# Recurrent layer: first halves of two outputs among the last gate products, and the late tokens' scale and shift on two engines

## The chip, the cores and the metric

The kernel runs on one core of a Trainium2 chip. The metric is the device time of one execution in microseconds (us), the median of several runs; lower is better. All data is float32.

## The reference, cut to what matters

A trunk of two layers over 512 latent tokens with 256 context tokens as a prefix. Layer 0 mixes with gated MLP and attention. Layer 1 mixes with a bidirectional recurrent block, whose code follows; after each mixer every token looks up experts (`peer_ffn`) by a product-key search. The change lies in `mixer_rglru`.

```python
h = modulate(rmsnorm(x, norm1_g[layer]), sh1, sc1)      # modulate: h * (1 + scale) + shift
y, yc = mixer_rglru(h, hc, ...)
x = x + g1 * y
x = x + g2 * peer_ffn(...)

def rglru_coeffs(xr, wa, ba, wx, bx, lam):
    b, n, _ = xr.shape
    xb = xr.reshape(b, n, N_RNN_BLOCKS, RNN_BLOCK)
    r = jax.nn.sigmoid(jnp.einsum('bnhi,hij->bnhj', xb, wa).reshape(b, n, D_RNN) + ba)
    i = jax.nn.sigmoid(jnp.einsum('bnhi,hij->bnhj', xb, wx).reshape(b, n, D_RNN) + bx)
    log_a = -RG_C * r.astype(jnp.float32) * jax.nn.softplus(-lam.astype(jnp.float32))
    u = jnp.sqrt(-jnp.expm1(2.0 * log_a)) * (i * xr).astype(jnp.float32)
    return jnp.exp(log_a), u

def mixer_rglru(h, hc, w_in, conv_w, conv_b, wa, ba, wx, bx, lam, w_out, need_ctx):
    z = h @ w_in
    gate, xr = z[..., :D_RNN], z[..., D_RNN:]
    xr = centred_dwconv(xr, conv_w, conv_b)
    ...
    for d in range(2):
        rev = d == 1
        ...
        al, ul = rglru_coeffs(xr, wa[d], ba[d], wx[d], bx[d], lam[d])
        a_pre, h_seq = lax.associative_scan(linear_combine, (al, ul), reverse=rev, axis=1)
        lat_states.append(h_seq + a_pre * h_end[:, None, :])
    y_rec = (lat_states[0] + lat_states[1]).astype(h.dtype)
    y = (jax.nn.gelu(gate) * y_rec) @ w_out
```

D_RNN is 1280, in ten blocks of 128 channels; the model width is 1024.

## The kernel before

The program is a row of stages, each with one block of code for every engine: modulation, the mixer of layer 0, experts of layer 0, the recurrent mixer of layer 1 (`mixer_rg_stage`), experts of layer 1. A stage begins when all engines have left the one before. Within a stage the order on each engine is the written one, and semaphores join the engines. Context tokens and the first latent tokens of the recurrent layer were projected earlier, during layer 0's expert stage; two tiles of 128 "late" tokens (`LTILES` = 2, `LATE` = 256 tokens) are left for the recurrent stage.

The recurrent stage in order:

- ScalarE sums squares of the two late tiles of `X` (L1804) and takes the root (L1808); VectorE scales the rows into `xs` (L1854). PE transposes each tile in eight pieces of 128x128 into the PSUM banks `TR` (L1747), which are banks 0 to 3 of `ps`. ScalarE applies scale and shift by channel and writes `hT`, eight operations a tile, through the helper `shift` (L844). In the profile `hT` goes by the name `early_hTn`.
- `project` (L1739) makes one block of 128 channels by 256 late tokens from eight products, with weights in a ring of four (`early_space` in the profile), into one of the two banks of `psG`; ScalarE copies it out (L1794) and counts `mm_free`. Five blocks come first. The table `follows` puts the other fifteen behind the gate products of units 0 to 14.
- A unit u is a block and a direction. There are four groups of five: blocks 0 to 4 forward, 0 to 4 backward, 5 to 9 forward, 5 to 9 backward. PE makes two gate products for a unit (L1759, 128x512 each) into six banks of `ps` in turn, and waits for `ri_taken` when they are full. ScalarE makes two sigmoids from them (L1828, L1832, each counts `ri_taken`) and a tanh (L1836). After five units come their five exponentials (L1843) and five roots (L1846), with table loads between. The GeLUs of five gate blocks (L1799) stand ahead of each of the last two groups.
- VectorE convolves blocks (L832, L835), multiplies a unit's input (L1866), and scans a unit: L1874 needs the exponential, L1877 the root, then the scan itself (L1880 forward, L1882 backward). For a backward unit L1888 adds the directions and L1890 multiplies by the gate and counts `y_done`; so the fifth count comes with unit 9 and the tenth with unit 19.
- The output: eight sets n = 0 to 7 (two halves of 512 columns, four tiles of tokens), each a sum of ten products k = 0 to 9 (L1772), one for each gated block. Those of n below 4 wait for `y_done` k + 1. First come the first halves (k below 5) of sets 0 to 3, then the second halves of 0 to 3, then sets 4 to 7 whole. The banks are 0 to 3 of `ps`, used twice. VectorE multiplies each finished set by a gain (L1911) and adds it to `X` (L1913).
- Sync issues the transfers. When the last projection is done it issues a gain row (L1726) and the first half of the output weights, 2560 KB (L1727, counted by `wout_in[0]`), into the place where the ring was. When all gate products are done it issues the second half (L1729) into the place of the gate weights.

In float32 each product of the code appears in the profile as two rows of PE.

Of the kernel before, what the change touches and what calls it, by code (L numbers as in the profile page):

```python
# [18 lines left out]
ALU = mybir.AluOpType  # L19
# [5 lines left out]
P = 128  # L25
TILE = 64
D = 1024
DC = D // P
# [1617 lines left out]
def mixer_rg_stage(nc, io, mod_dram, X, ident, eps, early, cl, cl2, rows, rows_in):  # L1646
# [6 lines left out]
    NBG = 5  # L1653
    RING = 4
    with ExitStack() as ctx:
        m = Pool(nc, ctx, "rg")
        LTILES = NT - ETILES
        LATE = LTILES * P
        XC, raw, G = early.raw[:, :, 0:SEQ], early.raw, early.G
        ba, bx = early.ba, early.bx  # L1660
        wg = m.sb("wg", [P, 4 * RB * P])
        wg_v = wg[:].rearrange("p (b a n) -> p b a n", a=4, b=RB)
        hT = early.hTn[:].rearrange("p b c t -> p (b c t)").rearrange("p (c t) -> p c t", c=DC)
# [18 lines left out]
        JOBS = 6  # L1682
        ps, psG = m.ps("ps", [P, JOBS, 512]), m.ps("psG", [P, 2, 512])
        TR = ps[:, 0:4, :].rearrange("p (a b) c -> p a (b c)", b=2)
        out_banks = [ps[:, n, :] for n in range(4)]
        w_in = [m.sem(f"w_in{r}") for r in range(RING)]
        wg_in = m.sem("wg_in")
        wout_in = [m.sem(f"wout_in{h}") for h in range(2)]
# [16 lines left out]
        follows = {}  # L1705
# [6 lines left out]
        with nc.Block() as block:  # L1712
# [18 lines left out]
            @block.tensor  # L1731
            def _(pe):
                def project(kind, b):
                    n = turn_of[kind, b]
                    pe.wait_ge(w_in[n % RING], 16 * (n // RING + 1))
                    if n >= 2:
                        pe.wait_ge(mm_free, n - 1)
                    for k in range(DC):
                        ins = nc.tensor.matmul(  # L1739
                            psG[:, n % 2, 0:LATE], W[:, n % RING, k, :], hT[:, k, :], start=(k == 0), stop=(k == DC - 1)  # L1740
                        )
                    ins.then_inc(block_done, 1)

                for t in range(LTILES):
                    pe.wait_ge(xs_ready, t + 1)
                    for c in range(DC):
                        ins = nc.tensor.transpose(TR[:, t, c * P : (c + 1) * P], xs[:, t, c * P : (c + 1) * P], ident[:])  # L1747
                    ins.then_inc(tr_ready, 1)
                pe.wait_ge(hT_ready, LTILES)
                for kind, b in first:  # L1750
                    project(kind, b)
                pe.wait_ge(wg_in, 16)
                for u, (b, d) in enumerate(units):
                    pe.wait_ge(conv_done, b + 1)
                    for k in range(2):
                        job = 2 * u + k
                        if job >= JOBS:
                            pe.wait_ge(ri_taken, job - JOBS + 1)
                        nc.tensor.matmul(  # L1759
                            ps[:, job % JOBS, :], wg_v[:, b, 2 * k + d, :], XC[:, b, :], start=True, stop=True  # L1760
                        ).then_inc(ri_ready, 1)
                    if u in follows:
                        project(*follows[u])
                pe.wait_ge(ri_taken, 2 * len(units))
                pe.wait_ge(mm_free, len(blocks))

                def output(n, k0, k1):
                    h, t = n // LT, n % LT
                    for k in range(k0, k1):
                        if n < 4:  # L1770
                            pe.wait_ge(y_done, k + 1)
                        ins = nc.tensor.matmul(  # L1772
                            out_banks[n % 4], G[:, k, t * P : (t + 1) * P], W_half[h][:, k, :],
                            start=(k == 0), stop=(k == RB - 1),
                        )
                    return ins

                pe.wait_ge(wout_in[0], 16)
                for n in range(4):
                    output(n, 0, NBG)  # L1780
                for n in range(2 * LT):
                    if n == LT:
                        pe.wait_ge(wout_in[1], 16)
                    if n >= 4:
                        pe.wait_ge(x_done, n - 3)
                    output(n, NBG if n < 4 else 0, RB).then_inc(out_ready, 1)

            @block.scalar
            def _(act):
# [18 lines left out]
                nc.scalar.activation(  # L1808
                    ss[:, LTILES:], ss[:, 0:LTILES], ACT.Sqrt, bias=eps[:, 0:1], scale=1.0 / D
                ).then_inc(std_ready, 1)  # L1810
                for t in range(LTILES):
                    act.wait_ge(tr_ready, t + 1)
                    for c in range(DC):
                        ins = early.shift(nc, act, hT[:, c, t * P : (t + 1) * P], TR[:, t, c * P : (c + 1) * P], 1, c)
                    ins.then_inc(hT_ready, 1)
                for kind, b in first:
                    take(kind, b)
                for g0 in range(0, len(units), NBG):
# [30 lines left out]
            def _(dve):  # L1849
# [3 lines left out]
                for t in range(LTILES):  # L1853
                    nc.vector.tensor_scalar(  # L1854
                        xs[:, t, :], X[:, ETILES + t, :], ss[:, LTILES + t : LTILES + t + 1], None, ALU.mult
                    ).then_inc(xs_ready, 1)
                def convolve(b):
                    dve.wait_ge(mm_free, turn_of["x", b] + 1)
                    early.convolve(nc, st, raw[:, b, :], SEQ, b, conv, conv_done)
                    dve.wait_ge(conv_done, b + 1)  # L1860
# [174 lines left out]
```

## Time and profile before

| | us |
|---|---|
| three runs | 4052.79, 4047.55, 4050.48 |
| median | 4050.48 |
| profiled execution, its own time | 4054.9 |
| its span, first to last instruction | 4053.1 |
| PE busy in the span (matmul) | 2780.4 |
| VectorE busy | 2599.9 |
| ScalarE busy | 1288.9 |
| GpSimd busy | 1508.7 |
| mean DMA rate | 364 GB/s |

The span is that of one execution taken by the hardware profiler. The two expert stages fill most of it, with the DMA engines at nine tenths or more; the recurrent stage is the gap in the DMA row between them, from about 2489 to 2709 us. Times in the rows below are microseconds from the start of the span. The granted clock of PE is a share of 2.4 GHz: 1.00 is 2.4 GHz and 0.50 is 1.2 GHz. An engine's busy time counts its instructions; what an engine waited for is inferred from semaphore events.

### The profile page before, as it was taken

The page shows a single profiled execution, that of the slowest core. Times are in us where ns is not written, and L with a number is a line of the kernel's source. Part 1 is how long each engine was busy: PE and PEld are TensorE (multiplying, and loading weights), DVE is VectorE, ACT ScalarE, POOL GpSimd, SP SyncE. Part 2 cuts the span into 40 slices and gives each one's busy share as a digit, 9 for nine tenths or more (in the row PEclk, how much of TensorE's full clock was granted, in tenths as well). Part 3 has the DMA queues.
Part 4 walks back from the last instruction along what each step waited for, and adds up shares of the span by engine and source line. Part 5 has one row for each costly group of instructions (what it writes and reads, how often), then busy time and mean ns, then how long its engine had stood idle before and what let it go on. Part 6 is the DMA issues. An engine that isn't in the chain of part 4 may idle for free. (4 is left out here: it accounts for less than half of the span.)

```text
span 4053.1 us, 45648 instructions
## 1 busy us (share of the span) xinstructions
PE 2780.4 (69%) x15856; PEld 1155.5 (29%) x15856; DVE 2599.9 (64%) x5962; ACT 1288.9 (32%) x4067; POOL 1508.7 (37%) x1284
## 2 busy tenths in 40 slices
PE   2998796767566666666678866876666666665554
PEld 0565332323222222223222323543322222221111
DVE  1155467787667676768756644647887667666444
ACT  1122124433222232232436522713333222222222
POOL 0000134454444444444444441004454444444443
PEclk7998898898888788788899987987888788878777
DMA  8116599999999999999999996329999999999998
GB/s 338 72 64 214 193 400 414 416 407 417 421 418 419 416 410 421 420 410 413 421 420 388 413 421 264 121 104 411 415 418 406 419 419 411 419 417 417 419 419 343
DMA packets 219927, 1475.91 MB, mean 364 GB/s; under 512 B 29136, under 2 KB 29392, under 8 KB 51760
## 3 DMA queue, kind: packets, MB, share of 16 engines
q0 software_dynamic: 184320, 1342.26, 80.3%
q1 hardware_dynamic: 35376, 130.73, 8.5%
q8 instruction: 125, 2.05, 0.2%
q14 instruction: 106, 0.87, 0.1%
HBM read 1470.70 MB, written 2.20 MB: 363 GB/s over the span
## 5 line engine op out<-in xcount | busy, mean ns | idle before, releaser
L1068 POOL DMA_INDIRECT peer_UV<-in_peer_uv,peer_experts x1280 | 1508.5, 1179 | 2513.6 <-PE peer_psY L1632 1650.9
L1632 PE MATMUL peer_psY<-peer_UV,peer_diag 64*64 64x512 f32 x10240 | 1648.7, 765 | 1101.1 <-ACT peer_diag L1131 1066.2
L1464 DVE CUSTOM_DVE_ANT_0 peer_UV<-peer_UV,early_h 128x1024 f32<-128x1024 f32 x768 | 937.6, 1223 | 567.0 <-DMA peer_UV<-in_peer_uv,peer_experts 565.6
L1632 PEld LDWEIGHTS peer_psY<-peer_UV,peer_diag 64*64 64x64 f32 x10240 | 381.9, 157 | 2170.3 <-ACT peer_diag L1131 1709.4
L1464 DVE CUSTOM_DVE_ANT_0 peer_UV<-peer_UV,peer_h 128x1024 f32<-128x1024 f32 x512 | 625.8, 1224 | 404.7 <-DMA peer_UV<-in_peer_uv,peer_experts 403.4
L1113 ACT ACTIVATE peer_act_out<-peer_dots 128x2 f32<-128x2 f32 x640 | 130.3, 204 | 2013.1 <-DVE peer_dots L1464 2012.7
L1131 ACT ACTIVATE peer_diag<-all_fold,peer_wgt 128x64 f32<-128x64 f32 x1280 | 375.3, 340 | 21.5
L1121 ACT ACTIVATE peer_wgt<-peer_act_out,peer_gate 128x1 f32<-128x1 f32 x1280 | 307.1, 287 | 22.0
L1528 PEld LDWEIGHTS peer_psq<-early_hTn,early_space 128*128 128x128 f32 x1536 | 184.8, 200 | 54.9 <-issue 51.7
L1528 PE MATMUL peer_psq<-early_hTn,early_space 128*128 128x128 f32 x1536 | 193.5, 286 | 1.2 <-ACT early_hTn L1093 1.2
L1585 PE MATMUL peer_psA<-early_space,early_EW 128*128 128x512 f32 (+1 forms) x320 | 141.8, 547 | 0.0
L1528 PEld LDWEIGHTS peer_psq<-peer_hT,peer_wq 128*128 128x128 f32 x1024 | 126.9, 205 | 38.4 <-issue 36.1
L1528 PE MATMUL peer_psq<-peer_hT,peer_wq 128*128 128x128 f32 x1024 | 132.9, 292 | 1.2 <-ACT peer_hT L1093 1.2
L634 PE MATMUL ab_MM<-ab_hT,early_space 128*128 128x384 f32 x320 | 110.0, 502 | 2.3 <-ACT ab_hT L270 2.3
L1464 DVE DVE_READ_ACCUMULATOR2_ANT peer_dots<- 128x1 f32 x1280 | 104.9, 82 | 0.0
L1585 PEld LDWEIGHTS peer_psA<-early_space,early_EW 128*128 128x128 f32 x320 | 52.9, 196 | 105.9 <-issue 103.7
L1739 PE MATMUL rg_psG<-early_hTn,early_space 128*128 128x256 f32 x320 | 77.4, 400 | 8.0 <-ACT early_hTn L844 4.1
L1102 ACT COPY peer_qT<-peer_psq 128x256 f32<-128x256 f32 x80 | 29.7, 371 | 151.6 <-PE peer_psq L1528 151.6
L634 PEld LDWEIGHTS ab_MM<-ab_hT,early_space 128*128 128x128 f32 x320 | 62.8, 197 | 46.9 <-issue 4.1
L1113 ACT ACT_TABLE_LOAD x55 | 70.6, 1283 | 3.6 <-DVE peer_dots L1464 2.6
L1739 PEld LDWEIGHTS rg_psG<-early_hTn,early_space 128*128 128x128 f32 x320 | 64.5, 202 | 25.2 <-issue 11.7
L225 PE MATMUL mod_acc<-mod_W,all_sT 128*2 128x512 f32 x192 | 27.7, 741 | 50.6 <-DMA mod_W<-in_mod_wT 50.6
(250 smaller groups left out, 2366.2 us busy)
## 6 DMA issues: line engine op xcount, KB each, us to landing
mod_W<-in_mod_wT SPq DMA_DIRECT2D x12, 2048.0 KB, 23.5
early_space<-in_mod_wT SPq DMA_DIRECT2D x48, 512.0 KB, 6.0
peer_UV<-in_peer_uv,peer_experts POOLq DMA_INDIRECT x1280, 11.1
early_EW<-in_rg_w_inT SPq DMA_DIRECT2D x20, 512.0 KB, 7.9
early_space<-in_rg_w_inT SPq DMA_DIRECT2D x20, 512.0 KB, 3.4
early_space<-in_ab_w_in SPq DMA_DIRECT2D x2, 4096.0 KB, 23.0
early_space<-in_peer_wqT SPq DMA_DIRECT2D x8, 1024.0 KB, 11.9
peer_wq<-in_peer_wqT SPq DMA_DIRECT2D x8, 1024.0 KB, 13.7
```

The lines of the kernel that those rows point to most:

```text
L225: ins = nc.tensor.matmul(acc[held(c), t % 2, :], sT[:, :, k], W[:, t % 2, c, k, :], start=(k == 0), stop=(k == DC - 1),)
L634: ins = nc.tensor.matmul(out, W[:, c, c0 : c0 + P], hT[:, c, h * HT : (h + 1) * HT], start=(c == 0), stop=(c == DC - 1))
L1068: pool.indirect_dma_start(UV[:, g % RING, :], None, uv_tab, bass.IndirectOffsetOnAxis(ap=experts[:, j % 2, s : s + 1], axis=0)).then_inc(u ...
L1102: nc.scalar.copy(qT[:, c % 2, :, :], psq[:, c % 2, :, :]).then_inc(q_copied, 1)
L1113: st.then(nc.scalar.activation(act_out[:, a : a + 2], dots[:, a : a + 2], ACT.Gelu_apprx_tanh))
L1121: nc.scalar.activation(wgt[:, a + i : a + i + 1], act_out[:, a + i : a + i + 1], ACT.Copy, scale=gate[:, j % 2, hd, k : k + 1],)
L1131: nc.scalar.activation(diag[:, g % DIAGS, :], fold[:], ACT.Copy, scale=wgt[:, a + i : a + i + 1]).then_inc(diag_ready, 1)
L1464: nc.vector.tensor_tensor_reduce(UV[:, r, 0:D], UV[:, r, 0:D], h[:, j % 2, :], 1.0, 0.0, ALU.mult, ALU.add, dots[:, g % DOTS : g % DOTS + ...
L1528: ins = nc.tensor.matmul(psq[:, c % 2, s, :], wq[:, hd, k, s * P : (s + 1) * P], hT[:, j % 2, k, :], start=(k == 0), stop=(k == DC - 1),)
L1585: ins = nc.tensor.matmul(psA[:, n % 2, 0 : a1 - a0], EW[:, n % 2, c, :], early.hT[:, c, a0:a1], start=(c == 0), stop=(c == DC - 1),)
L1632: ins = nc.tensor.matmul(psY[held, i, :], diag[rows, g % DIAGS, :], UV[rows, g % RING, D + PART * c : D + PART * c + PART], start=(hd == 0 ...
L1739: ins = nc.tensor.matmul(psG[:, n % 2, 0:LATE], W[:, n % RING, k, :], hT[:, k, :], start=(k == 0), stop=(k == DC - 1))
```

## The change

Two edits, both in `mixer_rg_stage`.

The first: ScalarE applies scale and shift to the first late tile only. The second tile's eight operations are on VectorE as multiply and add by channel from PSUM, in its program behind the scaling of `xs` and ahead of the first convolution, and wait for the second tile's transposes.

The second: sets 0 and 1 of the output have their sums in the two banks of `psG`, sets 2 and 3 in banks 0 and 1 of `ps` (and sets 4 to 7 likewise). The first half of set 0 stands behind the gate products of unit 16 and ahead of those of unit 17, the first half of set 1 between units 18 and 19. Each waits for all the projections to be copied, for the first half of the output weights and, as before, for `y_done`. The function `output` moves ahead of the loop over units and is not altered.

```diff
-        out_banks = [ps[:, n, :] for n in range(4)]
+        out_banks = [psG[:, 0, :], psG[:, 1, :], ps[:, 0, :], ps[:, 1, :]]
...
                     if u in follows:
                         project(*follows[u])
+                    if u in (3 * NBG + 1, 3 * NBG + 3):
+                        pe.wait_ge(mm_free, len(blocks))
+                        pe.wait_ge(wout_in[0], 16)
+                        output((u - 3 * NBG) // 2, 0, NBG)
                 pe.wait_ge(ri_taken, 2 * len(units))
-                pe.wait_ge(mm_free, len(blocks))
...
-                pe.wait_ge(wout_in[0], 16)
-                for n in range(4):
+
+                for n in range(2, 4):
                     output(n, 0, NBG)
...
-                for t in range(LTILES):
-                    act.wait_ge(tr_ready, t + 1)
-                    for c in range(DC):
-                        ins = early.shift(nc, act, hT[:, c, t * P : (t + 1) * P], TR[:, t, c * P : (c + 1) * P], 1, c)
-                    ins.then_inc(hT_ready, 1)
+                act.wait_ge(tr_ready, 1)
+                for c in range(DC):
+                    ins = early.shift(nc, act, hT[:, c, 0:P], TR[:, 0, c * P : (c + 1) * P], 1, c)
+                ins.then_inc(hT_ready, 1)
...
+                dve.wait_ge(tr_ready, LTILES)
+                for c in range(DC):
+                    ins = nc.vector.tensor_scalar(
+                        hT[:, c, P : 2 * P], TR[:, 1, c * P : (c + 1) * P], early.scol[:, 1, c : c + 1],
+                        early.bcol[:, 1, c : c + 1], ALU.mult, ALU.add,
+                    )
+                ins.then_inc(hT_ready, 1)
```

The order on PE from the gate products of unit 13 to the end of the stage, before. The number behind x counts products of the code.

```order
L1759 MATMUL rg_ps<-early_space,rg_wg 128x512 x2
L1739 MATMUL rg_psG<-early_hTn,early_space 128x256 x8
L1759 MATMUL rg_ps<-early_space,rg_wg 128x512 x10
L1772 MATMUL rg_ps<-early_space 128x512 x40
L1772 MATMUL rg_ps<-rg_wg,early_space 128x512 x40
```

The last gate products (ten: units 15 to 19) stand in one row, and all output products come behind them.

The same stretch of PE in the changed kernel, where the gate products are L1771 and the output products L1759.

```order
L1771 MATMUL rg_ps<-early_space,rg_wg 128x512 x2
L1739 MATMUL rg_psG<-early_hTn,early_space 128x256 x8
L1771 MATMUL rg_ps<-early_space,rg_wg 128x512 x4
L1759 MATMUL rg_psG<-early_space 128x512 x5
L1771 MATMUL rg_ps<-early_space,rg_wg 128x512 x4
L1759 MATMUL rg_psG<-early_space 128x512 x5
L1771 MATMUL rg_ps<-early_space,rg_wg 128x512 x2
L1759 MATMUL rg_ps<-early_space 128x512 x10
L1759 MATMUL rg_psG<-early_space 128x512 x10
L1759 MATMUL rg_ps<-early_space 128x512 x10
L1759 MATMUL rg_psG<-rg_wg,early_space 128x512 x20
L1759 MATMUL rg_ps<-rg_wg,early_space 128x512 x20
```

The ten gate products are now 4, 4 and 2, with five output products in each of the two gaps; ten first-half products instead of twenty follow the last.

The start of the stage on ScalarE, before and then changed.

```order
L1808 ACTIVATE rg_ss<-rg_ss,all_eps 128x2
L844 ACTIVATE early_hTn<-rg_ps,early_bcol,early_scol 128x128 x16
L1794 COPY early_space<-rg_psG 128x256 x5
L1828 ACT_TABLE_LOAD
L1828 ACTIVATE early_space<-rg_ps,early_ba 128x512
```

```order
L1811 ACTIVATE rg_ss<-rg_ss,all_eps 128x2
L844 ACTIVATE early_hTn<-rg_ps,early_bcol,early_scol 128x128 x8
L1797 COPY early_space<-rg_psG 128x256 x5
L1830 ACT_TABLE_LOAD
L1830 ACTIVATE early_space<-rg_ps,early_ba 128x512
```

And the start of the stage on VectorE in the changed kernel.

```order
L1856 TENSOR_SCALAR rg_big<-all_X,rg_ss 128x1024 x2
L1861 TENSOR_SCALAR early_hTn<-rg_ps,early_scol,early_bcol 128x128 x8
L832 TENSOR_SCALAR early_h<-early_space,early_cw,early_cb 128x512
L835 SCALAR_TENSOR_TENSOR early_h<-early_space,early_cw,early_h 128x512 x2
L835 SCALAR_TENSOR_TENSOR early_space<-early_space,early_cw,early_h 128x512
```

Eight of ScalarE's sixteen operations (L844) have gone to VectorE (L1861), between the scaling and the first convolution.

## Rows read from the trace of the kernel before

**Rows 1.** Windows: us of the stretch, busy us by engine, granted clock, DMA share, GB/s.
```profile
2600.00:2700.00 100.00, 85.10 (x195) 38.64 (x194) 54.00 (x70) 32.77 (x51) 0.00 (x0) 0.90 0.15 58
...
3000.00:4053.00 1053.00, 639.72 (x3960) 211.22 (x3952) 669.72 (x1469) 296.71 (x1093) 473.78 (x405) 0.79 0.99 409
```

**Rows 2.** Timeline (start, us, engine, line, operation, [idle before]), stage start, PE and ScalarE.
```profile
2494.55 3.67 PE L1747 MATMUL rg_ps<-all_ident,rg_big 128*128 128x128 f32 x16 [10.54 <-DVE rg_big L1854]
2496.55 5.71 ACT L844 ACTIVATE early_hTn<-rg_ps,early_bcol,early_scol 128x128 f32<-128x128 f32 x16 [3.05 <-PE rg_ps L1747]
...
2502.31 20.07 PE L1739 MATMUL rg_psG<-early_hTn,early_space 128*128 128x256 f32 x80 [4.09 <-ACT early_hTn L844]
```

**Rows 3.** Timeline, ScalarE, units 15, 17, 19, and the last five roots.
```profile
2620.42 0.69 ACT L1828 ACTIVATE rg_big<-rg_ps,early_ba 128x512 f32<-128x512 f32 x1
...
2623.94 0.70 ACT L1828 ACTIVATE rg_big<-rg_ps,early_ba 128x512 f32<-128x512 f32 x1
...
2628.01 0.73 ACT L1832 ACTIVATE rg_big<-rg_ps,early_bx 128x512 f32<-128x512 f32 x1
...
2635.16 2.71 ACT L1846 ACTIVATE rg_big<-rg_big 128x512 f32<-128x512 f32 x5
```

**Rows 4.** Timeline, PE, gate products (L1759) and output products (L1772).
```profile
2607.07 5.31 PE L1759 MATMUL rg_ps<-early_space,rg_wg 128*128 128x512 f32 x12
...
2621.25 6.50 PE L1759 MATMUL rg_ps<-early_space,rg_wg 128*128 128x512 f32 x8 [8.86 <-ACT rg_big L1828]
...
2628.80 20.01 PE L1772 MATMUL rg_ps<-early_space 128*128 128x512 f32 x46 [1.05 <-ACT rg_big L1832]
...
2651.77 2.07 PE L1772 MATMUL rg_ps<-early_space 128*128 128x512 f32 x2 [2.96 <-DVE early_space L1890]
...
2655.87 16.58 PE L1772 MATMUL rg_ps<-early_space 128*128 128x512 f32 x32 [2.02 <-DVE early_space L1890]
```

**Rows 5.** Timeline, VectorE, unit 15's steps ahead of its scan.
```profile
2635.24 0.68 DVE L1874 SCALAR_TENSOR_TENSOR rg_big<-rg_big 128x512 f32<-128x512 f32 x1
...
2635.96 0.69 DVE L1877 TENSOR_TENSOR rg_big<-rg_big 128x512 f32<-128x512 f32 x1
```

**Rows 6.** Groups by form (busy us, mean ns of one), 128x128 from PSUM.
```profile
L552 DVE SCALAR_TENSOR_TENSOR ab_t<-ab_MM,ab_gcol,early_hTn 128x128 f32<-128x128 f32 x24 | 6.8, 345 | 0.2
...
L603 DVE COPY early_h<-ab_MM 128x128 f32<-128x128 f32 x8 | 2.3, 291 | 9.0 <-PE ab_MM L724 9.0
...
L844 ACT ACTIVATE early_hTn<-rg_ps,early_bcol,early_scol 128x128 f32<-128x128 f32 x16 | 5.7, 498 | 3.0 <-PE rg_ps L1747 3.0
```

**Rows 7.** Timeline, PE, projections: one in the beat, one after a wait.
```profile
2529.11 3.62 PE L1739 MATMUL rg_psG<-early_hTn,early_space 128*128 128x256 f32 x16
...
2590.25 6.64 PE L1739 MATMUL rg_psG<-early_hTn,early_space 128*128 128x256 f32 x16 [3.41 <-ACT early_space L1794]
```

**Rows 8.** Output weights: their issues, the windows at their ends, and the second's landing.
```profile
2607.95 0.33 SPq L1727 DMA_DIRECT2D early_space<-in_rg_w_outT  x1
2627.78 0.33 SPq L1729 DMA_DIRECT2D rg_wg<-in_rg_w_outT  x1
...
2617.00:2618.00 1.00, 0.00 (x0) 0.00 (x0) 0.00 (x0) 0.99 (x3) 0.00 (x0) 0.50 0.10 41
...
2636.00:2637.00 1.00, 1.00 (x3) 0.38 (x2) 0.96 (x2) 1.00 (x3) 0.00 (x0) 1.00 0.05 20
...
DMA to landing us min/median/max: 9.3/9.3/9.3
```

**Rows 9.** Windows, columns as in rows 1: the clock where it rises.
```profile
2504.00:2506.00 2.00, 2.00 (x6) 1.55 (x6) 0.00 (x0) 0.00 (x0) 0.00 (x0) 0.50 0.02 8
...
2596.00:2598.00 2.00, 2.00 (x7) 1.22 (x6) 1.94 (x2) 0.58 (x2) 0.00 (x0) 0.94 0.00 0
...
2625.00:2627.00 2.00, 2.00 (x4) 0.81 (x3) 1.93 (x5) 2.00 (x5) 0.00 (x0) 0.51 0.01 4
...
2661.00:2662.00 1.00, 1.00 (x4) 0.40 (x3) 0.00 (x0) 0.00 (x0) 0.00 (x0) 0.96 0.00 0
```

More of the change, by code:

```diff
@@ L1752, in _, with output @@
                 pe.wait_ge(wg_in, 16)
+                def output(n, k0, k1):
+                    h, t = n // LT, n % LT
+                    for k in range(k0, k1):
+                        if n < 4:
+                            pe.wait_ge(y_done, k + 1)
+                        ins = nc.tensor.matmul(
+                            out_banks[n % 4], G[:, k, t * P : (t + 1) * P], W_half[h][:, k, :],
+                            start=(k == 0), stop=(k == RB - 1),
+                        )
+                    return ins
                 for u, (b, d) in enumerate(units):
@@ L1763, in _ @@
                         project(*follows[u])
+                    if u in (3 * NBG + 1, 3 * NBG + 3):
+                        pe.wait_ge(mm_free, len(blocks))
+                        pe.wait_ge(wout_in[0], 16)
+                        output((u - 3 * NBG) // 2, 0, NBG)
                 pe.wait_ge(ri_taken, 2 * len(units))
-                pe.wait_ge(mm_free, len(blocks))
[L1767 to L1776, printed above, removed]
-                pe.wait_ge(wout_in[0], 16)
-                for n in range(4):
+                for n in range(2, 4):
                     output(n, 0, NBG)
@@ L1856, in _ @@
                     ).then_inc(xs_ready, 1)
+                dve.wait_ge(tr_ready, LTILES)
[3 more added lines that the diff above has]
+                        early.bcol[:, 1, c : c + 1], ALU.mult, ALU.add,
+                    )
+                ins.then_inc(hT_ready, 1)
                 def convolve(b):
```

## The prediction, made before the changed kernel was timed

> **What bounds the kernel now.** I first read the busy time by stage. In the expert stage that fills the last quarter the transfers hold the DMA engines at 0.99 of their capacity, and nothing in it is touched. In the recurrent stage, which lies between 2489 and 2709 us of the span, the DMA share is 0.15 in the stretch shown, PE is busy for 85 us of 100, and the granted clock is 0.90 in the mean, between two levels [rows 1]. So any effect arises in these 220 us, and it moves the end one for one, since the next stage can't start before.
>
> Next the timeline of that stage, engine by engine, asking at each place who is waited for. There are four parts.
> (a) The start: eight transposes for each of the two late tiles, then sixteen scale-and-shift operations on ScalarE, then PE's first projection. The reader is to see that PE waits 4.09 us and starts at 2502.31, right behind the last of these [rows 2].
> (b) The projections and gate products, up to 2607. PE sets the pace, and ScalarE waits for it.
> (c) From 2607.6 to about 2636 ScalarE sets the pace: exponentials, roots, GeLUs, then the sigmoids of units 15 to 19 one after the other with no gap, then their exponentials and roots [rows 3]. PE has filled its six gate banks by 2612.4 and is idle until 2621.25 [rows 4].
> (d) VectorE's five last scans, 4.1 us each, back to back from 2635.24 [rows 5] until the tenth gated block is ready at about 2655.8. PE waits for them: 2.96 us before 2651.77 and 2.02 us before 2655.87. Only after the tenth gated block does it run all that is left, without a wait [rows 4].
>
> **The scale and shift.** Removed: eight of ScalarE's sixteen operations (5.71 us for 16, so 0.36 each). Added: eight on VectorE, which is idle there. The first tile's eight start at 2496.55 as before and are through 8 x 0.36 = 2.9 us later, at 2499.4. VectorE starts when the last transpose is done, at 2494.55 + 3.67 = 2498.2 [rows 2]. The trace has no 128x128 scale-and-shift from PSUM on VectorE. The nearest row is a copy of this size from PSUM, 0.291 us; a two-input operation of the size took 0.345 us [rows 6]. With 0.291 it is 2.3 us, and the end 2500.6; PE starts 1.7 us earlier. Taking 0.345 the gain is 1.3. At the other end these may overlap one another as ScalarE's do (0.36 apart where the mean of one is 0.498, a ratio of 0.72 [rows 6]): 0.291 x 0.72 = 0.21, an end at 2499.9 and a gain of 2.4. I take 1.7, as the copy reads the same size from the same memory. The row shows 0.291 us for 128 elements. The Trainium skill (VectorE: DVE Perf Modes, on the TRN2 errata) gives 120 + FD cycles at 0.96 GHz, 0.26 us, by which the gain would be an estimated 2.0 us instead of 1.7.
>
> What carries this gain: PE's steady beat (a projection of 3.62 us behind each pair of gate products) is bounded by PE, and the weight loads are released by PE's own progress, so all of (b) moves [rows 7]. The gates' weights are first used behind the first five projections, at 2522, and no bytes are under way from 2504 on [rows 2, 9]. So (a) is worth -1.7 us, between -2.4 and -1.3.
>
> **The output products.** A product of the code is two rows of the trace: ten rows make one first half (k = 0 to 4). At the high clock one takes 5.31 / 12 = 0.44 us with its end, 0.43 in the beat; at the low clock it is 0.85 (twice that; eight took 6.50) [rows 4]. So a first half is 4.3 us or 8.5 us.
>
> What is removed behind the last gate product is 2 x 4.3 = 8.6 us of PE from the run that begins at 2628.80. I price that at nothing: PE ran 20.01 us there, then waited 2.96 us and 2.02 us for VectorE's scans [rows 4]. Without those 8.6 us it waits longer for the same scans. What follows 2655.87 (the last product of output 0, the second halves of 1, 2, 3, and four whole outputs) is the same work. If the cover were gone, 8.6 us would be the most it could bring; it would take scans that end over 5 us sooner.
>
> What is added is a place in PE's queue ahead of gate products. Two waits come with the first piece. That for the last projection's copy is over at 2607.6. That for the first half of the output weights is not: the transfer is issued at 2607.95, and its bytes flow until 2617.1 (41 GB/s in the slice from 2617 to 2618, a tenth of the full rate of about 410). The second half, of the same size, stops at about 2636.1 (20 GB/s from 2636 to 2637) and is counted as landed 9.3 us after its issue at 2627.78, which is 2637.1, so a landing is about 0.9 us behind the last bytes [rows 8]. I take 2618.0. Between 2610.7, when the gate products of unit 16 are done (eight rows of 0.43 us from 2607.07), and 2618.0 PE stands still with the gate products of unit 17 queued behind the wait. Before, those were done by 2612.4 [rows 4].
>
> Then the first piece runs. After such a gap the clock is low: before, PE stopped at 2612.4, and what it ran from 2621.25 ran at half rate, a granted clock of 0.5 or 1.2 GHz [rows 4, 9]. From a start at the low clock it rose after 5.7, 6.0 and 5.2 us (2621.25 to 2627.0, 2590.25 to 2596.2, 2655.87 to 2661.1) [rows 4, 7, 9]. With 5.5 us the piece takes 5.5 + (8.5 - 5.5) / 2 = 7.0 us, to 2625.0; bounds 4.3 and 8.5. Two pairs of gate products (units 17, 18), 1.7 us each, end at 2628.4. The second piece, at the high clock, takes 4.3 us, to 2632.7. Unit 19's pair is done at 2634.4.
>
> Who waits for that: ScalarE began unit 17 at 2623.94 and unit 19's second sigmoid at 2628.01 [rows 3]. Now they can't begin before 2625.9 and 2634.5, the last 6.5 us later. All that is behind it on ScalarE is later by as much: five exponentials, a table load, five roots. The first root's end (2635.16 + 0.54 = 2635.7) is what the multiply of unit 15's scan needs; VectorE came to that at 2635.96, so the slack is 0.2 us [rows 3, 5]. The five scans and all after them are 6.5 - 0.2 = 6.3 us later. Bounds: all at the high clock, 2.7 us less, 3.6; first piece wholly low, 1.5 more, 7.8. Even with the weights there in time the second piece alone would cost: unit 18's products can't start before ScalarE frees a bank at 2621.25, the piece takes 4.3 to 8.5 us before unit 19's, which were done at 2627.75 (2621.25 + 6.50) [rows 4].
>
> **Sum.** -1.7 + 6.3 = +4.6 us. On the profiled execution, 4054.9 us (span 4053.1 and 1.8 around it), that gives 4059.5. That execution lies 4.4 us above the median of the three runs, 4050.48, and the forecast is for a median: 4055.1. A measurement of this kernel tells about 0.2%, 8.1 us, from no change, so I forecast no change that can be told, with the sign slower.
>
> **Rivals.**
> 1. The inserted products delay nobody, because PE's place in the queue has more room than I count; only the first edit is left, -1.7 us, 4048.8. For it: PE is idle for 8.9 us at this place, and two pieces at the high clock fit in 8.6 us. Against it: the weights come at 2618, the second piece stands behind a bank that is freed at 2621.1, and ScalarE has no gap from 2620.42 on (unit 17 two units of 1.76 us later) [rows 3, 4, 8]. It needs unit 19's products within 0.2 us of their old time. The trace shows nothing run past a waiting product: PE was idle until ScalarE freed a bank, though all its output products but for their weights lay behind. The Trainium skill (TensorE: Matmul & The Clock Gate, Part 2) says that matmuls stay in program order and only weight loads are pulled ahead, which speaks against this rival; were it otherwise, the second edit would cost nothing. Chance 10%.
> 2. The inserted products pay: PE is the late one at the tenth scan. It would save up to 8.6 us, and with the first edit 10.3: 4040.2. It decides only if PE has still a first half to do when the tenth block is ready; the waits of 2.96 and 2.02 us say it has not [rows 4]. 2%.
> 3. Slower by more than can be taken for noise: the clock stays low through both pieces and the gate products between, since PE has an idle gap before each. The price: 8.5 + 3.4 + 3.4 + 8.5 + 3.4 = 27.2 us from 2618.0 to 2645.2 instead of 2634.4, 10.8 us more, so 4065.9. It decides from 3.5 us above my sum (all beyond 4058.6), that is from 7 us more at the low clock. For it: before, the clock stayed low until 2627.0 though PE was at work from 2621.25. Against: it rose within 6.0 us each time that PE ran on, and here PE runs 16 us without a gap [rows 4, 7, 9]. 6%.
> 4. The first edit gives nothing (VectorE's eight take over 0.5 us each): +6.3, 4056.8. 5%.
>
> **How the numbers follow.** The forecast's own case, from 3.6 - 2.4 = +1.2 to 7.8 - 1.3 = +6.5 us, has 77%: 4051.7 to 4057.0. A median of few runs moves by 2.5 us either way (4047.55 to 4052.79 before), and the clock's phase at four cold starts by about 1 us, so 4049 to 4060. Taking in rival 1 and 4, the range is 4047 to 4061, leaving out under 2 in 10. Slower by over 8.1 us: rival 3 and the far end of noise, 8%. Faster by over 8.1 us: rival 2 and as much noise, 4%. The same: 88%.
>
> **What would show it.** In the timeline of after: PE's first projection 1.7 us sooner behind the transposes; PE idle behind unit 16's gate products for about 7 us until the output weights are in, then ten rows on psG of which the first six or so are twice as long; ten more between unit 18 and unit 19; ScalarE waiting for PE before the sigmoids of unit 17 and, for longest, 19; the first root's end 6.5 us later against the last projection's copy, and the tenth scan with it; PE's waits for VectorE longer by some 10 us in all. I am wrong if unit 19's second sigmoid ends as long after that copy as before (rival 1), if the clock is low through both pieces (rival 3), or if the stage's end moves by another sum than its two terms, which would be the clock in the last run of products or the next stage's transfers.

## The result, and the profile after

The changed kernel takes 4053.91 us in the median of 17 runs, the kernel before 4047.55 us in the median of 17. The ratio is 1.0014 with a 95% interval of 1.0007 to 1.0020: by the ratio 5.7 us slower, between 2.8 and 8.1. That lies above zero and within the 0.2% that the prediction called no change. Single runs scatter by 16 to 17 us (4037.37 to 4053.38 before, 4045.14 to 4062.49 after), so what each edit does is read from the traces, inside the recurrent stage.

The start of the stage, timeline of the changed kernel (start, us, engine, line, operation, idle before it). It answers to [rows 2].

```profile
2487.71 3.68 PE L1747 MATMUL rg_ps<-all_ident,rg_big 128*128 128x128 f32 x16 [10.51 <-DVE rg_big L1856]
2489.72 2.91 ACT L844 ACTIVATE early_hTn<-rg_ps,early_bcol,early_scol 128x128 f32<-128x128 f32 x8 [3.05 <-PE rg_ps L1747]
2491.43 2.64 DVE L1861 TENSOR_SCALAR early_hTn<-rg_ps,early_scol,early_bcol 128x128 f32<-128x128 f32 x8 [3.11 <-PE rg_ps L1747]
...
2494.13 20.37 PE L1739 MATMUL rg_psG<-early_hTn,early_space 128*128 128x256 f32 x80 [2.74 <-DVE early_hTn L1861]
```

VectorE's eight operations take 2.64 us, 0.33 each, and end behind ScalarE's. PE's first projection starts 6.42 us behind the first transpose, where it was 7.76: 1.34 us gained.

PE around the gate products (L1771) and output products (L1759), timeline, answering to [rows 4].

```profile
2597.64 3.60 PE L1771 MATMUL rg_ps<-early_space,rg_wg 128*128 128x512 f32 x8
2608.39 6.58 PE L1759 MATMUL rg_psG<-early_space 128*128 128x512 f32 x10 [7.16 <-issue]
2614.81 3.60 PE L1771 MATMUL rg_ps<-early_space,rg_wg 128*128 128x512 f32 x8
2618.24 4.45 PE L1759 MATMUL rg_psG<-early_space 128*128 128x512 f32 x10
2622.53 1.88 PE L1771 MATMUL rg_ps<-early_space,rg_wg 128*128 128x512 f32 x4
2625.20 8.85 PE L1759 MATMUL rg_ps<-early_space 128*128 128x512 f32 x20 [0.78 <-ACT rg_big L1834]
...
2635.79 1.12 PE L1759 MATMUL rg_psG<-early_space 128*128 128x512 f32 x2 [1.75 <-DVE early_space L1900]
2639.89 2.07 PE L1759 MATMUL rg_psG<-early_space 128*128 128x512 f32 x2 [2.98 <-DVE early_space L1900]
2643.99 2.07 PE L1759 MATMUL rg_psG<-early_space 128*128 128x512 f32 x2 [2.03 <-DVE early_space L1900]
2648.09 2.07 PE L1759 MATMUL rg_psG<-early_space 128*128 128x512 f32 x2 [2.03 <-DVE early_space L1900]
2652.19 7.74 PE L1759 MATMUL rg_psG<-early_space 128*128 128x512 f32 x12 [2.03 <-DVE early_space L1900]
```

Behind unit 16's gate products PE stands for 7.16 us. The view puts that down to "issue", that is, to nothing that it shows; the only wait on PE here that isn't over is the one for the output weights. The windows of the same stretch (columns as in [rows 1]) show that the bytes stop at the end of that gap, and where the clock is back at 2.4 GHz:

```profile
2607.00:2608.00 1.00, 0.00 (x0) 0.00 (x0) 0.00 (x0) 1.00 (x1) 0.00 (x0) 0.50 0.10 41
...
2608.00:2610.00 2.00, 1.61 (x2) 0.83 (x3) 0.00 (x0) 1.97 (x7) 0.00 (x0) 0.50 0.00 0
...
2612.00:2613.00 1.00, 1.00 (x3) 0.46 (x2) 0.73 (x2) 1.00 (x3) 0.00 (x0) 0.73 0.00 0
```

Then come the first piece (6.58 us, its first rows at the low clock), the gate products of units 17 and 18, the second piece (4.45 us) and unit 19's. ScalarE's timeline, answering to [rows 3], shows who waits:

```profile
2597.84 0.37 ACT L1797 COPY early_space<-rg_psG 128x256 f32<-128x256 f32 x1 [2.15 <-PE rg_psG L1739]
...
2615.87 0.69 ACT L1830 ACTIVATE rg_big<-rg_ps,early_ba 128x512 f32<-128x512 f32 x1 [1.25 <-PE rg_ps L1771]
...
2623.59 0.69 ACT L1830 ACTIVATE rg_big<-rg_ps,early_ba 128x512 f32<-128x512 f32 x1 [3.80 <-PE rg_ps L1771]
2624.45 0.69 ACT L1834 ACTIVATE rg_big<-rg_ps,early_bx 128x512 f32<-128x512 f32 x1 [0.17 <-PE rg_ps L1771]
...
2631.55 2.71 ACT L1848 ACTIVATE rg_big<-rg_big 128x512 f32<-128x512 f32 x5
```

Before, ScalarE had no wait here. Now it waits 1.25 us for unit 17 and 3.80 us for unit 19, and VectorE, in its timeline, waits 3.77 us for the first root where it had none ([rows 5]):

```profile
2632.28 0.69 DVE L1887 TENSOR_TENSOR rg_big<-rg_big 128x512 f32<-128x512 f32 x1 [3.77 <-ACT rg_big L1848]
...
2651.45 0.69 DVE L1900 TENSOR_TENSOR early_space<-early_space,early_h 128x512 f32<-128x512 f32 x1
```

To compare traces I use marks: T is the start of ScalarE's first square of the stage, C the start of its copy of the last projection, S that of unit 19's second sigmoid, Y the end of the tenth gated block, E the start of the first ScalarE operation of the next stage. (The first expectations use P, PE's restart, which is 0.05 us behind Y.) For before they are 2489.56, 2607.27, 2628.01, 2655.81, 2709.11.

| trace | first transpose to first projection | C - T | S - C | Y - C | E - Y | E - T |
|---|---|---|---|---|---|---|
| before | 7.76 | 117.71 | 20.74 | 48.54 | 53.30 | 219.55 |
| after | 6.42 | 115.11 | 26.61 | 54.30 | 53.04 | 222.45 |
| difference | -1.34 | -2.60 | +5.87 | +5.76 | -0.26 | +2.90 |

(C - T contains the 1.34 us of the start. The rest of its difference, 1.26 us, lies in the projections: one of them took 5.11 us where it had taken 6.64 [rows 7], and the first took 0.29 us longer to its copy.) The profiled execution of the changed kernel took 4051.46 us, 3.4 less than that of before, with a stage that is 2.9 us longer: the other 6.3 us arose outside the stage, in the scatter of the expert stages.

### The profile page after: what moved, and what is told of

It is laid out like the page before. It is cut to its first block and busy times, and to the rows that moved or that the text cites. A ratio compares the mean times of both kernels' runs of the same rounds, so it can differ in the third digit from the quotient of the medians.

```text
span 4049.6 us, 45649 instructions
## 1 busy us (share of the span) xinstructions
PE 2784.6 (69%) x15856; PEld 1155.3 (29%) x15856; DVE 2602.3 (64%) x5970; ACT 1286.8 (32%) x4059; POOL 1505.9 (37%) x1284
## 5 line engine op out<-in xcount | busy, mean ns | idle before, releaser
L1296 DVE MAX8 peer_best<-peer_S 128x8 f32<-128x128 f32 x160 | 38.7, 284 | 36.6 <-ACT peer_S L1108 36.6
```

Of the source, the lines that this page charges most:

```text
L1296: st.did(nc.vector.max(best[:, s, 0:8], S[:, c % 2, s, :]))
```

## The experiments

Each was timed beside runs of the kernel before on the same chip. The marks of all are in a table at the end of this section.

**The first edit alone.** On the kernel before:

```diff
-                for t in range(LTILES):
-                    act.wait_ge(tr_ready, t + 1)
-                    for c in range(DC):
-                        ins = early.shift(nc, act, hT[:, c, t * P : (t + 1) * P], TR[:, t, c * P : (c + 1) * P], 1, c)
-                    ins.then_inc(hT_ready, 1)
+                act.wait_ge(tr_ready, 1)
+                for c in range(DC):
+                    ins = early.shift(nc, act, hT[:, c, 0:P], TR[:, 0, c * P : (c + 1) * P], 1, c)
+                ins.then_inc(hT_ready, 1)
...
+                dve.wait_ge(tr_ready, LTILES)
+                for c in range(DC):
+                    ins = nc.vector.tensor_scalar(
+                        hT[:, c, P : 2 * P], TR[:, 1, c * P : (c + 1) * P], early.scol[:, 1, c : c + 1],
+                        early.bcol[:, 1, c : c + 1], ALU.mult, ALU.add,
+                    )
+                ins.then_inc(hT_ready, 1)
```

> The first edit alone: scale and shift shared, the output products as in the kernel before. Marks in a trace: C is the start of ScalarE's copy of the last projection, S is the start of unit 19's second sigmoid, P is PE's restart behind the tenth gated block, the stage runs from ScalarE's first square to the first operation of the next stage. Before: S - C 20.7, P - C 48.6, stage 219.5. Theory (the two edits add up, and each acts only at its own place): PE's first projection starts 6.4 us behind the first transpose where it was 7.8, S - C stays 20.7, P - C 48.6, stage 218.2, total 1.3 us below before. Rival (the gain is eaten by the clock or by ScalarE later on): the start is as early, but the stage is still 219.5 or more.

Measured: 4046.29 us in the median of 11 runs, before 4048.04 of 33; ratio 0.9992 (0.9983 to 1.0001). The start is 6.41, S - C 20.73, Y - C 48.55. The three marks are those of the theory: the gain is at its place and nothing behind C reacts. The stage is 213.42, 4.8 us shorter than expected. The reason is not the edit. After a wait of the same length the first projection of the third group of units took 6.64 us in the kernel before [rows 7] and here:

```profile
2585.33 3.69 PE L1739 MATMUL rg_psG<-early_hTn,early_space 128*128 128x256 f32 x16 [3.40 <-ACT early_space L1794]
```

The windows show the clock with it (columns as in [rows 1]), first of this run, then of the kernel before:

```profile
2585.00:2587.00 2.00, 1.67 (x8) 1.53 (x9) 1.93 (x4) 2.00 (x5) 0.00 (x0) 1.00 0.00 0
...
2590.00:2592.00 2.00, 1.75 (x4) 1.51 (x5) 1.93 (x3) 2.00 (x5) 0.00 (x0) 0.50 0.00 0
```

That is 2.95 us. The first projection took 1.05 us less (6.30 us from its start to its copy before, 5.25 here), and E - Y is 0.78 less, which with 1.35 of the start is 6.13 of the 6.13 us. Whether the clock is at 2.4 GHz behind this gap differs from trace to trace. The total agrees with -1.3 us and does not exclude zero.

**The second edit alone.** The changed kernel with the edit to ScalarE and VectorE taken back (the diff above, reversed).

> The second edit alone: both first halves between gate products, banks as in the change, scale and shift all on ScalarE. Theory: S - C 26.6 and P - C 54.3 as in the changed kernel, stage 225.3, total 5.8 us above before. Rival (the loss comes from sharing scale and shift, or from both together): S - C about 20.7 and no loss.

Measured: 4055.79 us (11 runs) against 4048.04, ratio 1.0016 (1.0007 to 1.0025): 6.5 us slower, between 2.8 and 10.1. S - C 26.69, Y - C 54.38. The rival has fallen: the whole loss is there without the first edit. The stage of 224.1 us is 1.2 below the sum, again with a faster projection behind the gap (5.19 us where it was 6.64).

**Only the first piece.**

```diff
-                    if u in (3 * NBG + 1, 3 * NBG + 3):
+                    if u == 3 * NBG + 1:
                         pe.wait_ge(mm_free, len(blocks))
                         pe.wait_ge(wout_in[0], 16)
-                        output((u - 3 * NBG) // 2, 0, NBG)
+                        output(0, 0, NBG)
...
-                for n in range(2, 4):
+                for n in range(1, 4):
                     output(n, 0, NBG)
```

> The changed kernel with only the piece between the gate products of units 16 and 17; the first half of set 1 is back behind the last gate product. Theory (a piece costs by how much the gate products behind it come later than ScalarE wants them): the weights are there about 10.5 us behind C, the piece takes 6.6, unit 17's second sigmoid starts 18.9 us behind C where it was 17.2, and as ScalarE then runs without a gap, S - C is 22.4; of it 0.2 is slack, so P - C is 50.0 and the total is 1.3 - 1.4 or about as before. Rival (the wait for the output weights is the whole loss): S - C 26.6 and P - C 54.3 as in the changed kernel.

Measured: 4050.18 us (11 runs), ratio 1.0004 (0.9994 to 1.0013). S - C 23.50, Y - C 51.20. Nearer to the theory (22.4, 50.0) than to the rival (26.6, 54.3), but 1.1 us above it. The timeline of PE shows why:

```profile
2614.43 6.99 PE L1759 MATMUL rg_psG<-early_space 128*128 128x512 f32 x10 [7.83 <-issue]
```

The weights came 11.23 us behind C (2603.20), where I had used 10.55 of the changed kernel, and the piece took 0.4 us longer. Both go straight into unit 17, for which ScalarE now waits 2.35 us:

```profile
2622.32 0.69 ACT L1830 ACTIVATE rg_big<-rg_ps,early_ba 128x512 f32<-128x512 f32 x1 [2.35 <-PE rg_ps L1771]
```

**Only the second piece.** The same edit with `u == 3 * NBG + 3`: set 0's first half between units 18 and 19.

> The changed kernel with only one piece (set 0), between the gate products of units 18 and 19, where the weights are long there. Theory (the place in the queue costs by itself): unit 18's products start 14.0 us behind C, at the low clock; the piece of ten rows is then partly at the low clock and takes 5.3, so S - C is 24.4, P - C 52.2, total 3.6 - 1.3 = 2.3 us above before. Rival (only the wait for weights costs): S - C 20.7, P - C 48.6, total 1.3 below before.

Measured: S - C 24.71, Y - C 52.39, as the theory had it (24.4, 52.2), and not the rival's 20.7 and 48.6. PE's timeline:

```profile
2621.29 3.75 PE L1771 MATMUL rg_ps<-early_space,rg_wg 128*128 128x512 f32 x4 [8.86 <-ACT rg_big L1830]
2624.83 5.43 PE L1759 MATMUL rg_psG<-early_space 128*128 128x512 f32 x10
2630.10 1.88 PE L1771 MATMUL rg_ps<-early_space,rg_wg 128*128 128x512 f32 x4
```

With its weights there, the piece still costs 3.85 us of Y - C (52.39 less 48.54): unit 18's products can't start before ScalarE frees a bank. The timed result doesn't show it: 4046.66 us (11 runs), ratio 0.9994 (0.9985 to 1.0003), where +2.3 us (1.0006) was expected. That number stands just outside the interval. The mark inside the stage is clear. The total is not explained and may be chance: the eleven runs lie between 4040.59 and 4058.93, and the profiled one is the longest.

Singly the pieces cost 2.66 and 3.85 us of Y - C, together 5.76 in the changed kernel and not 6.5: the first raises the clock for what follows (unit 18's pair took 3.75 us at the low clock above, and two pairs 3.60 in the changed kernel).

**The weights of the pieces first.** In the changed kernel, on Sync, with one more wait on PE ahead of the second halves:

```diff
-                sp.dma_start(g1, mod_dram[1, 1, 2].partition_broadcast(P)).then_inc(g1_in, 16)
-                sp.dma_start(W_half[0], io["rg_w_outT"][0].rearrange("p (k n) -> p k n", k=RB)).then_inc(wout_in[0], 16)
+                w_out0 = io["rg_w_outT"][0].rearrange("p (k n) -> p k n", k=RB)
+                sp.dma_start(W_half[0][:, 0:NBG, :], w_out0[:, 0:NBG, :]).then_inc(wout_in[0], 16)
+                sp.dma_start(W_half[0][:, NBG:RB, :], w_out0[:, NBG:RB, :]).then_inc(wlate_in, 16)
+                sp.dma_start(g1, mod_dram[1, 1, 2].partition_broadcast(P)).then_inc(g1_in, 16)
...
+                pe.wait_ge(wlate_in, 16)
                 for n in range(2 * LT):
```

> The changed kernel with the output weights' first half issued as two transfers, blocks 0 to 4 first (1280 KB) and with the gain row behind both; the second halves of the sets wait for the rest. Marks as in the first runs: C is the copy of the last projection, S unit 19's second sigmoid, y10 the end of the tenth gated block. Theory: the weights that the first piece needs are there about 6 us behind C where it was 10.5, the piece ends before ScalarE wants unit 17, and the first piece costs nothing. The second still does: S - C 21.8 if the clock stays high over the short gap, 24.4 if it falls; y10 - C 49.4 (or 52.2) against 54.3 of the change; total 0.5 below before (or 2.3 above). Rival (the position alone decides, whenever the weights come): y10 - C stays about 54.

Measured: 4049.75 us (11 runs) against 4050.12 (23), ratio 0.9998 (0.9989 to 1.0007). S - C 21.97, Y - C 49.66: 4.64 us of the 5.76 are back. PE's timeline (gate products L1774, output L1762; C is 2599.19):

```profile
2605.30 6.15 PE L1762 MATMUL rg_psG<-early_space 128*128 128x512 f32 x10 [2.72 <-issue]
2611.29 3.83 PE L1774 MATMUL rg_ps<-early_space,rg_wg 128*128 128x512 f32 x8
2614.95 4.46 PE L1762 MATMUL rg_psG<-early_space 128*128 128x512 f32 x10
2619.24 1.88 PE L1774 MATMUL rg_ps<-early_space,rg_wg 128*128 128x512 f32 x4
```

The piece starts 6.11 us behind C, and ScalarE's sigmoids of units 15 to 18 are again without a wait. What is left is the second piece, by which ScalarE waits for unit 19's first product:

```profile
2620.30 0.69 ACT L1834 ACTIVATE rg_big<-rg_ps,early_ba 128x512 f32<-128x512 f32 x1 [0.80 <-PE rg_ps L1774]
```

So of the changed kernel's 5.76 us the late weights are 4.64, and the second position is the other 1.12. These are shares as the clock was there: alone, run in part at the low clock, the second piece cost 3.85 us.

This run moves two things out of the way of the first piece, the second 1280 KB of the weights and the gain row, and no run separates them. The DMA view has the gain row's size:

```profile
early_hTn<-modulation SPq DMA_DIRECT2D x1, 512.0 KB
```

At the 409 GB/s of [rows 1] these are an estimated 3.2 and 1.3 us, 4.5 together, and the first piece started 4.44 us sooner behind C (6.11 for 10.55). So by this estimate more than a quarter came from the gain row, which stood ahead of the weights in the kernel before.

**Both pieces where PE has nothing else.** With the split load:

```diff
-                    if u in (3 * NBG + 1, 3 * NBG + 3):
+                    if u == 3 * NBG + 2:
                         pe.wait_ge(mm_free, len(blocks))
                         pe.wait_ge(wout_in[0], 16)
-                        output((u - 3 * NBG) // 2, 0, NBG)
+                        output(0, 0, NBG)
+                        output(1, 0, NBG)
```

> As the split load, but both pieces stand together behind the gate products of unit 17, when the six gate banks are full and PE has nothing else. Theory: they run from about 6 to 14.7 us behind C, unit 18's products come at 16.4 where they are wanted at 18.4; S - C 20.7, y10 - C 48.6, both as before. It also tells whether moving 8.6 us of PE work out of the run behind the gate products gains anything by itself: by the prediction nothing, so the total is that of the first edit, 1.3 below before. Rival (the moved work pays once it delays nobody): up to 8.6 us more, 9.9 below before.

Measured: 4046.24 us (12 runs), ratio 0.9993 (0.9984 to 1.0002). S - C 20.74, Y - C 48.55, E - Y 52.52: to 0.02 us the marks of the first edit alone. PE's timeline:

```profile
2607.79 8.82 PE L1762 MATMUL rg_psG<-early_space 128*128 128x512 f32 x20 [0.89 <-issue]
2616.45 3.60 PE L1774 MATMUL rg_ps<-early_space,rg_wg 128*128 128x512 f32 x8
2623.31 10.54 PE L1762 MATMUL rg_ps<-early_space 128*128 128x512 f32 x20 [3.26 <-ACT rg_big L1839]
```

Nothing is delayed, 8.6 us of PE work have left the run behind the gate products, and the stage ends no sooner. So moving these products is worth nothing here, as the prediction priced it.

**A use for the idle time.** If PE's waits for the scans are idle time, work from behind the tenth block has to move into them. All eight sets get a bank, and sets 4 to 7 make their first halves ahead too (no pieces among the gate products). The split load stays, and `out_banks[n % 4]` becomes `out_banks[n]` where PE writes and VectorE reads:

```diff
-        out_banks = [psG[:, 0, :], psG[:, 1, :], ps[:, 0, :], ps[:, 1, :]]
+        out_banks = [psG[:, 0, :], psG[:, 1, :]] + [ps[:, n, :] for n in range(6)]
...
-                for n in range(2, 4):
+                for n in range(4):
                     output(n, 0, NBG)
+                pe.wait_ge(wout_in[1], 16)
+                for n in range(4, 8):
+                    output(n, 0, NBG)
+                pe.wait_ge(wlate_in, 16)
                 for n in range(2 * LT):
-                    if n == LT:
-                        pe.wait_ge(wout_in[1], 16)
-                    if n >= 4:
-                        pe.wait_ge(x_done, n - 3)
-                    output(n, NBG if n < 4 else 0, RB).then_inc(out_ready, 1)
+                    output(n, NBG, RB).then_inc(out_ready, 1)
```

> A new use of the idle time: each of the eight sets has its own bank, and the first halves of sets 4 to 7 are made ahead of the tenth gated block too; no piece between gate products; first edit and split load kept. Theory: PE now has 40 first-half products behind the last gate product, 34.4 us from 21.2 behind C to 55.8, so PE and not VectorE is late (y10 is at 48.6). Then 40 products, 34.4 us, and the stage ends 93.4 behind C where it was 101.8: 8.5 less, with the first edit 9.8 below before. Rival (the second half of the weights comes too late, or the tail's length is set by VectorE's adds): less than 3 below before.

Measured: 4037.04 us (5 runs) against 4050.12, ratio 0.9967 (0.9954 to 0.9980), 13.4 us less, between 8.1 and 18.6. E - Y falls from 53.30 to 44.24. Y - C is 48.56. The expected 9.8 us lie within the interval. PE (gate products L1774, output L1762) runs without a wait from the first output product to the last:

```profile
2623.57 8.85 PE L1762 MATMUL rg_psG<-early_space 128*128 128x512 f32 x20 [1.62 <-ACT rg_big L1835]
2632.26 8.75 PE L1762 MATMUL rg_ps<-early_space 128*128 128x512 f32 x20
2640.85 17.33 PE L1762 MATMUL rg_ps<-rg_wg,early_space 128*128 128x512 f32 x40
2658.01 8.75 PE L1762 MATMUL rg_psG<-early_space 128*128 128x512 f32 x20
```

It is done with the first halves at 2658.0, 7.4 us behind the tenth gated block (2650.61): PE is now the late one.

**The same with both pieces behind unit 17.**

> Eight banks, and the first halves of sets 0 and 1 both behind the gate products of unit 17. Theory: now that PE is the bound behind the last gate product, the 8.6 us that are moved pay: first halves end at about 47 behind C, just ahead of y10 at 48.6, the stage ends 86.2 behind C, 15.7 less than before, with the first edit 17.0 below before (4031). Rival (moved pieces are worth nothing in any setting): the same as the eight banks alone.

Measured: 4029.28 us (5 runs), ratio 0.9950 (0.9937 to 0.9963), 20.3 us less, between 15.0 and 25.5, which holds the expected 17.0. The stage is 199.71 us, and E - Y 35.66, 8.58 below the eight banks alone. By the medians of five runs each the step is 7.8 us. PE's timeline (C is 2599.34, Y 2647.90):

```profile
2605.42 8.82 PE L1762 MATMUL rg_psG<-early_space 128*128 128x512 f32 x20 [0.97 <-issue]
2614.08 3.60 PE L1774 MATMUL rg_ps<-early_space,rg_wg 128*128 128x512 f32 x8
2620.87 8.85 PE L1762 MATMUL rg_ps<-early_space 128*128 128x512 f32 x20 [3.19 <-ACT rg_big L1838]
2629.56 17.33 PE L1762 MATMUL rg_ps<-rg_wg,early_space 128*128 128x512 f32 x40
2646.72 8.75 PE L1762 MATMUL rg_psG<-early_space 128*128 128x512 f32 x20
```

The last first half ends at 2646.7, 1.2 us ahead of the tenth gated block. The same move of 8.6 us that was worth nothing with four banks is worth 8.6 us once PE is the last to be ready.

| trace | first projection | C - T | S - C | Y - C | E - Y | E - T | ratio to before |
|---|---|---|---|---|---|---|---|
| first edit alone | 6.41 | 112.35 | 20.73 | 48.55 | 52.52 | 213.42 | 0.9992 |
| second edit alone | 7.75 | 116.68 | 26.69 | 54.38 | 53.04 | 224.10 | 1.0016 |
| first piece only | 6.40 | 116.12 | 23.50 | 51.20 | 53.63 | 220.95 | 1.0004 |
| second piece only | 6.39 | 115.28 | 24.71 | 52.39 | 52.98 | 220.65 | 0.9994 |
| split load | 6.42 | 115.44 | 21.97 | 49.66 | 52.71 | 217.81 | 0.9998 |
| both behind unit 17 | 6.41 | 115.18 | 20.74 | 48.55 | 52.52 | 216.25 | 0.9993 |
| eight banks | 6.07 | 112.19 | 20.74 | 48.56 | 44.24 | 204.99 | 0.9967 |
| eight banks, both pieces | 6.41 | 115.49 | 20.74 | 48.56 | 35.66 | 199.71 | 0.9950 |

(With eight banks alone the transposes took 3.33 us where they took 3.65 to 3.68 in the other traces; hence its 6.07.)

## Why the prediction was right, and where its sizes were off

- **The sum.** +4.6 us was forecast; the ratio gives +5.7 (2.8 to 8.1), and the marks at the two places give -1.34 + 5.76 = +4.4. Both agree with it. That the absolute forecast, 4055.1, comes within 1.2 us of the measured 4053.91 is luck in part: its base, the median of three runs, lay 2.9 us above that of 17, and the change came out larger by the medians (6.4). In the two profiled executions the stage itself is longer by only 2.90 us. The prediction named such a difference as a sign of being wrong and looked for it in the last run of products; of the 1.5 us, 1.26 lay in the projections (above), where traces differ by up to 3 us though they have the same first edit. The kernel got slower, which the prediction gave as the sign while it called the size too small to tell.
- **Scale and shift.** The place and the sign were right, the size was off: 1.34 us for the 1.7 I took, at the edge of the bounds (1.3 to 2.4). The step that failed is the choice of the row. I took the copy of the same size (0.291 us); the operations came 0.33 us apart, near the two-input operation (0.345) that I had as the other bound. Overlap, my reason for the far end, was there (the mean of one is recorded at 0.404), but from a longer duration than I had assumed. The figure of the Trainium skill (VectorE: DVE Perf Modes, on the TRN2 errata), 0.26 us, by which the estimate was 2.0, was further off against the measured 0.33.
- **The gain is carried to the end.** The first edit alone has the marks behind C of the kernel before. C - T is 115.1 in the changed kernel against 117.7, more than 1.34 less, but the eight traces with the edit lie between 112.2 and 116.1 and the two without at 116.7 and 117.7, and single projections account for up to 3 us of it. So no more than the direct row is shown. The first projection took 5.25 to 6.63 us to its copy in the eight traces with the edit and 6.30 and 6.75 in the two without; whether PE's shorter wait ahead of it (2.74 us for 4.09) also helps the clock, so few traces don't decide. And one premise was misread: the prediction has no bytes under way from 2504 on, but the projections' weights are issued until 2580 (the row below, from the kernel before). It did no harm, since the gates' weights, issued before them, are used only from 2522 on.

```profile
2508.60 71.71 SPq L1720 DMA_DIRECT2D early_space<-in_rg_w_inT  x16
```

- **Removed products priced at nothing.** Right, and shown by itself with both pieces behind unit 17. But PE's waits for VectorE ahead of the tenth block grew only from 4.98 us (2.96 and 2.02, [rows 4]) to 10.82 (1.75, 2.98 and three of 2.03), by 5.8 and not by "some 10". The 8.6 us of products are gone, and of those left eight rows and not two now stand in pairs between waits, at about 1 us a row and not 0.43.
- **The late weights.** I had the first piece start 10.7 us behind C; it was 10.55 (11.23 in the first piece's own trace). It took 6.58 us where I had 7.0: the clock rose about 4.2 us behind its start (0.73 in the slice from 2612 to 2613), where 5.5 had been taken. The split load gave back 4.64 us, the gain row's part in it included, which the prediction didn't count by itself.
- **The second piece.** Right that it costs by itself: 3.85 us alone by the marks in its trace, though its timed runs show no loss.
- **ScalarE and VectorE behind them.** Unit 19's second sigmoid came 5.87 us later for 6.5, the tenth block 5.76 for 6.3; the slack of 0.2 us was 0.1.
- **The rivals.** That the pieces delay nobody is out by ScalarE's waits of 1.25 and 3.80 us. It also asked whether PE passes a waiting product: it stood for 7.16 us with ready gate products behind. That they pay is out in this kernel, and true with eight banks: the condition I gave, PE with a first half still to do at the tenth block, is the one that decided. The clock did not stay low through both pieces: the second took 4.45 us, the high clock's time. That the first edit gives nothing is out by the start.

## What to carry to other kernels

Filling an idle stretch of an engine brings nothing unless that engine is late at the next point where it is waited for; look for what ends that wait first, and count what stands in the queue behind each inserted piece. A piece belongs behind the last product that a consumer still needs (here with the banks full), with its operands already landed, and a transfer cut so that the needed part comes first can matter more than the position. Where an engine is idle because it waits for a late event, look for work that stands behind that event and can go ahead of it. Here the first edit, the split load, eight banks instead of four and both pieces behind unit 17 together save 20 us, where the change as it stood cost 5.7; without the pieces the same kernel saves 13.4.

## What the runs showed that was not expected

Behind the same wait of 3.40 to 3.41 us the same projection took 6.64, 5.11, 3.69, 5.19, 6.57, 6.45, 6.58, 5.13, 3.69 and 6.66 us in the ten traces: the clock is sometimes kept over the gap, sometimes not, and comes back after a varying time. One such place is worth up to 3 us, as much as the edits that were to be measured. And eight operations of VectorE on 128x128 from PSUM with two scalars by channel, 0.33 us apart, cost nearly what ScalarE's do (0.36): VectorE, which starts 1.71 us later because it waits for the second tile, ends 1.44 us later than ScalarE (2494.07 and 2492.63), and it is VectorE that PE now waits for.
